# Product-key retrieval: candidate lists of 112 sums taken two at a time, row pairs dealt out anew, and the end of the kernel cut into tiles

### What is the reference?

```python
    q = (xt @ w_pq).reshape(n_tok, PEER_HEADS, 2, PEER_HALF).astype(jnp.float32)
    s1 = jnp.einsum('thc,kc->thk', q[:, :, 0], sub_keys1.astype(jnp.float32))   # 8 heads, 128 keys
    s2 = jnp.einsum('thc,kc->thk', q[:, :, 1], sub_keys2.astype(jnp.float32))
    v1, i1 = lax.top_k(s1, PEER_TOPK)                                           # 16 of 128
    v2, i2 = lax.top_k(s2, PEER_TOPK)
    cand = (v1[..., :, None] + v2[..., None, :]).reshape(n_tok, PEER_HEADS, PEER_TOPK * PEER_TOPK)
    sc, ic = lax.top_k(cand, PEER_TOPK)                                         # 16 of 256
    e1 = jnp.take_along_axis(i1, ic // PEER_TOPK, axis=-1)
    e2 = jnp.take_along_axis(i2, ic % PEER_TOPK, axis=-1)
    experts = (e1 * PEER_KEYS + e2).reshape(n_tok, PEER_HEADS * PEER_TOPK)
    gate = jax.nn.softmax(sc, axis=-1).reshape(n_tok, PEER_HEADS * PEER_TOPK).astype(h.dtype)
    # for every token
    act = jax.nn.gelu(jnp.einsum('tkd,td->tk', u_tab[ec], xc), approximate=False)
    y = jnp.einsum('tk,tkd->td', gc * act, v_tab[ec])
    # behind both: h = LN2(ALPHA * h + y)
```

### What was edited?

Selections are made for two heads at a time, with their instructions interleaved. Of the 16 x 16 sums only the first four rows and, of the other twelve, the first four columns are formed: 112. The keys are found by one exclusive-or of 16-bit codes and a minimum, in place of a comparison and a product of 32 bits. Pairs move: six more in the attention output, six more in the product stage (now four or five behind each joint selection), ten fewer in the scatter stage, two fewer in the second half of the table sums. The statistics of the norms behind the output projection are taken per block of 256 columns, and the inverse deviation takes fewer steps. The last three blocks of the second table are summed output half by output half, and each half is worked up and stored by itself. The kept input of the dense tiles is fetched eight blocks before the end in place of behind the last. ScalarE's places for its share of the work follow the new dealing.

```diff
-YO_PAIRS, TAIL_PAIRS = 44, 48
-TOP_PAIRS = 8
+YO_PAIRS, TAIL_PAIRS = 48, 54
+TOP_PAIRS = 36
 NORM_PAIRS = 6
-REST_PAIRS = 30
-TOP_LATE, TOP_SOON, LATEST = 46, 53, 116
-X_PAIRS = (22, 0)
+REST_PAIRS = 8
+SHARE_AFTER = 5
+STEP_PAIR = 2
+TOP_ROWS, TOP_COLS = 4, 4
+CANDS = TOP_ROWS * TOPK + (TOPK - TOP_ROWS) * TOP_COLS
+KEY_BITS, ROW_BITS = 7, 11
+X_PAIRS = (12, 0)
 V_PAIRS = (100, PAIRS_IN - TAIL_PAIRS - NORM_PAIRS - TOP_PAIRS - REST_PAIRS - sum(X_PAIRS) - 100)
 SUM_FROM = TAIL_PAIRS + NORM_PAIRS + TOP_PAIRS + REST_PAIRS - LAG
 SUMMED = range(SUM_FROM, SUM_FROM + X_PAIRS[0])
...
+LAST = 3
+OUT_CHUNKS = D // CHUNK
...
-TOP_PAIR = {TOPK * (s - 2) + TOP_AT: s for s in range(2, GN)}
-TOP_PAIR = {TOP_LATE if s == 4 else TOP_SOON if s == 5 else TOPK * 5 if s == 7 else LATEST if s == 8 else p: s for p, s in TOP_PAIR.items()}
+TOP_PAIR = {6: 2, 55: 4, 74: 6, 117: 8, 134: 10, 166: 12, 198: 14}
...
-HELD, EXP_AT = 48, 40
+HELD, EXP_AT = 48, 57
+TOP_FROM, TOP_END = 4, 54
+BACK_AT = KEYS - 8
...
-        return max(0, YO_PAIRS * (n - FIRST_TOPS) // (YO_UNITS - 1 - FIRST_TOPS))
+        return max(0, min(YO_PAIRS, YO_PAIRS * (n - FIRST_TOPS) // (YO_UNITS - 2 - FIRST_TOPS)))
...
+        cand = early[:, 0:STEP_PAIR * CANDS].rearrange("p (s c) -> p s c", s=STEP_PAIR)
+        pick = early[:, 256:768].bitcast(U16).rearrange("p (s x k a) -> p s x k a", s=STEP_PAIR, x=2, k=TOPK)
...
+        found = early[:, 768:800].bitcast(U16).rearrange("p (s x k) -> p s x k", s=STEP_PAIR, x=2)
+        codes = early[:, 800:832].bitcast(U16).rearrange("p (s x k) -> p s x k", s=STEP_PAIR, x=2)
+        wanted = early[:, 832:848].bitcast(U16).rearrange("p (s k) -> p s k", s=STEP_PAIR)
...
+                if e == BACK_AT:
+                    sp.wait_ge(u_used, GN * TOPK)
+                    sp.wait_ge(h_out, 16)
+                    sp.dma_start(h_back, h_kept.rearrange("p (r d) -> p r d", r=GT)).then_inc(h_in, 16)
...
-            sp.wait_ge(u_used, GN * TOPK)
-            sp.wait_ge(h_out, 16)
-            sp.dma_start(h_back, h_kept.rearrange("p (r d) -> p r d", r=GT)).then_inc(h_in, 16)
...
+            def last_sums():
+
+                for e in range(KEYS - LAST, KEYS):
+                    pe.wait_ge(vt_landed[e % TAB_RING], 16 * (e // TAB_RING + 1))
+                for r in range(GT):
+                    for half in range(2):
+                        for e in range(KEYS - LAST, KEYS):
+                            last = table_sum(e, r, half)
+                        last.then_inc(y_full, 1)
...
-            for e in range(KEYS):
+            for e in range(KEYS - LAST):
                 table_sums(e)
...
+            last_sums()
...
-                for _ in range(3):
-                    c.link(nc.vector.tensor_tensor(rs[:, 3, at_n], rs[:, 2, at_n], rs[:, 2, at_n], ALU.mult))
-                    c.link(nc.vector.tensor_tensor(rs[:, 3, at_n], rs[:, 3, at_n], rs[:, 0, at_n], ALU.mult))
-                    c.link(nc.vector.tensor_scalar(rs[:, 4, at_n], rs[:, 3, at_n], -0.5, 1.5, ALU.mult, ALU.add))
-                    c.link(nc.vector.tensor_tensor(rs[:, 2, at_n], rs[:, 2, at_n], rs[:, 4, at_n], ALU.mult))
+                for old, new in ((2, 4), (4, 2), (2, 4)):
+                    c.link(*[nc.vector.scalar_tensor_tensor(
+                        out=rs[:, 3, r:r + 1], in0=rs[:, old, r:r + 1], scalar=rs[:, 5, r:r + 1],
+                        in1=rs[:, old, r:r + 1], op0=ALU.mult, op1=ALU.mult) for r in tiles])
+                    c.link(nc.vector.scalar_tensor_tensor(out=rs[:, new, at_n], in0=rs[:, 3, at_n], scalar=1.5,
+                                                          in1=rs[:, old, at_n], op0=ALU.add, op1=ALU.mult))
...
+                    wait_done(dve, key)
+                    column_stats(h_tile(tile), r, n, OUT_CHUNKS)
...
             def first_norm(g):
-                wait_done(dve, ("WO", g, 3, len(GROUPS[g]) - 1))
-                layer_norm(h_tile, list(GROUPS[g]), c, gain_in, 64, h1_ready)
-
...
+                c.wait()
+                inverse_deviations(list(GROUPS[g]), OUT_CHUNKS)
+                dve.wait_ge(gain_in, 64)
+                for r in GROUPS[g]:
+                    normalised(h_tile(r), r, slice(0, D), h1_ready)
+
...
+                        if r == 1:
+                            dve.wait_ge(dve_step, replaced[n])
+                        c.add(nc.vector.max(v12[:, i, x, top], src))
+                        known.append(c.value())
+                    for (i, x, src), value in zip(halves, known):
+                        dve.wait_ge(dve_step, value)
+                        c.add(nc.vector.max_index(i12[:, i, x, top], v12[:, i, x, top], src))
+                    for i, x, src in halves if r == 0 else ():
+                        c.add(nc.vector.match_replace(src, v12[:, i, x, top], src, LOWEST))
+                        replaced.append(c.value())
+
+            def top_pairs(first):
+
+                steps = slice(first, first + STEP_PAIR)
+                c.wait()
+                wide = cand[:, :, 0:TOP_ROWS * TOPK].rearrange("p s (a b) -> p s a b", a=TOP_ROWS)
+                narrow = cand[:, :, TOP_ROWS * TOPK:CANDS].rearrange("p s (a b) -> p s a b", b=TOP_COLS)
+                c.add(nc.vector.tensor_tensor(
+                    wide, v12[:, :, 0, 0:TOP_ROWS].unsqueeze(3).broadcast_to([P, STEP_PAIR, TOP_ROWS, TOPK]),
+                    v12[:, :, 1, :].unsqueeze(2).broadcast_to([P, STEP_PAIR, TOP_ROWS, TOPK]), ALU.add))
+                c.add(nc.vector.tensor_tensor(
+                    narrow, v12[:, :, 0, TOP_ROWS:TOPK].unsqueeze(3).broadcast_to([P, STEP_PAIR, TOPK - TOP_ROWS, TOP_COLS]),
+                    v12[:, :, 1, 0:TOP_COLS].unsqueeze(2).broadcast_to([P, STEP_PAIR, TOPK - TOP_ROWS, TOP_COLS]), ALU.add))
+                summed = c.value()
+                c.add(nc.vector.tensor_tensor(codes, i12[:], iota_z[:].unsqueeze(1).broadcast_to([P, STEP_PAIR, 2, TOPK]),
+                                              ALU.add))
+                dve.wait_ge(dve_step, summed)
...
+                    known = []
+                    for i in range(STEP_PAIR):
+                        c.add(nc.vector.max(best[:, first + i, top], cand[:, i, :]))
+                        known.append(c.value())
+                    for i in range(STEP_PAIR):
+                        dve.wait_ge(dve_step, known[i])
+                        c.add(nc.vector.max_index(pos[:, i, top], best[:, first + i, top], cand[:, i, :]))
+                    for i in range(STEP_PAIR if r == 0 else 0):
+                        c.add(nc.vector.match_replace(cand[:, i, :], best[:, first + i, top], cand[:, i, :], LOWEST))
                     c.wait()
-
...
-                c.link(nc.vector.tensor_tensor(cand, v12[:, 0, :].unsqueeze(2).broadcast_to([P, TOPK, TOPK]),
-                                               v12[:, 1, :].unsqueeze(1).broadcast_to([P, TOPK, TOPK]), ALU.add))
-                flat = lambda t: t.rearrange("p a b -> p (a b)")
-                for r in range(2):
-                    lo, hi = 8 * r, 8 * r + 8
-                    src = flat(cand if r == 0 else candb)
-                    c.link(nc.vector.max(best[:, s, lo:hi], src))
-                    c.add(nc.vector.max_index(pos[:, lo:hi], best[:, s, lo:hi], src))
-                    if r == 0:
...
+                c.link(nc.vector.scalar_tensor_tensor(out=wanted, in0=skip, scalar=0.0, in1=place, op0=ALU.max,
+                                                      op1=ALU.add))
+                for i in range(STEP_PAIR):
+                    c.add(nc.vector.tensor_tensor(
+                        pick[:, i], codes[:, i].unsqueeze(2).broadcast_to([P, 2, TOPK, TOPK]),
+                        wanted[:, i].unsqueeze(1).unsqueeze(3).broadcast_to([P, 2, TOPK, TOPK]), ALU.bitwise_xor))
+                c.wait()
+                rows = lambda t: t.rearrange("p s x k -> p (s x k)")
+                into = found if first < GN else keys_raw[:, first - GN:first - GN + STEP_PAIR]
+                c.add(nc.vector.tensor_reduce(rows(into), pick.rearrange("p s x k a -> p (s x k) a"), AX.X, ALU.min))
...
-                c.link(nc.vector.tensor_scalar(ab[:, 0, :], pos[:], 4, None, ALU.logical_shift_right),
-                       nc.vector.tensor_scalar(ab[:, 1, :], pos[:], TOPK - 1, None, ALU.bitwise_and))
-                c.link(nc.vector.tensor_tensor(
-                    pick.rearrange("p x k a -> p (x k) a"),
-                    ab[:].rearrange("p x k -> p (x k)").unsqueeze(2).broadcast_to([P, 2 * TOPK, TOPK]),
-                    iota_f[:].unsqueeze(1).broadcast_to([P, 2 * TOPK, TOPK]), ALU.is_equal))
-                c.link(nc.vector.tensor_tensor(
-                    pick, pick, i12[:].unsqueeze(2).broadcast_to([P, 2, TOPK, TOPK]), ALU.mult))
...
                 tail_unit(key)
-                if FIRST_TOPS - 4 < n <= FIRST_TOPS:
-                    half = n - (FIRST_TOPS - 3)
-                    (top_pairs if half % 2 else top_halves)(half // 2)
```

(91 more changed lines are left out.)

94 lines of the change are left out of this document (43 added, 51 removed).

### What did one profiled run look like?

One profiled execution on the slowest core, in us unless ns is written; L12 is line 12 of the kernel. 1 busy time (PEld: TensorE's weight loads), 2 busy tenths in 40 slices (PEclk: granted clock), 3 DMA queues, 4 the chain that ended last, 5 costly groups with the idle time before them and its releaser, 6 DMA issues.

```text
span 1757.1 us, 18670 instructions
## 1 busy us (share of the span) xinstructions
PE 1667.0 (95%) x6844; PEld 1168.2 (66%) x6844; DVE 1195.2 (68%) x2485; ACT 241.5 (14%) x499; POOL 633.5 (36%) x536
## 2 busy tenths in 40 slices
PE   7999999989999779999998999999999999999996
PEld 6788878977555566888787666666666666344442
DVE  4443167121479779999887998886966777866666
ACT  1301034101112001211211221101101001000000
POOL 2000000000147713112664444656546645575340
PEclk9999999999999889999999999999999999999998
DMA  8615300874589967566998889999999999999995
GB/s 285 203 50 150 102 12 1 258 240 138 179 292 352 395 224 258 185 202 204 404 409 330 256 275 320 410 409 409 409 410 410 410 409 409 399 409 409 409 390 195
DMA packets 211623, 510.53 MB, mean 291 GB/s; under 512 B 14488, under 2 KB 109721, under 8 KB 210213
## 3 DMA queue, kind: packets, MB, share of 16 engines
q0 software_dynamic: 74672, 271.55, 40.5%
q1 hardware_dynamic: 136860, 237.79, 38.2%
HBM read 497.71 MB, written 16.29 MB: 293 GB/s over the span
## 4 chain that ended last, share of the span: by engine, by line
PE 68%; DVE 18%; DMA 9%; issue 3%; POOL 1%; ACT 1%; SPq 0%; DVEq 0%; ACTq 0%
PE ps L692 68%; DMA arena<-in_v_tab_dram 4%; DMA arena<-in_v_tab_dram,experts 2%; DVE arena L1477 2%; DVE arena L1503 2%; DVE arena L1462 2%; DVE i L1396 1%; DMA arena<-in_w_in_dram 1%; DMA arena<-in_w_mem_kv_dram 1%; DVE pos L1411 1%; DVE v L1395 1%; DVE best L1410 1%; PE ps L704 1%; DVE arena L1466 1%; DVE arena L1543 1%
## 5 line engine op out<-in xcount | busy, mean ns | idle before, releaser
L692 PE MATMUL ps<-arena 128*128 128x256 f32 (+7 forms) x5784 | 1476.8, 416 | 46.1 <-issue 9.2
L692 PEld LDWEIGHTS ps<-arena 128*128 128x128 f32 (+2 forms) x5784 | 1004.1, 188 | 506.0 <-issue 270.3
L654 POOL DMA_INDIRECT arena<-in_u_tab_dram,experts x256 | 328.6, 1284 | 740.2 <-DVE dots L1477 421.6
L1477 DVE CUSTOM_DVE_ANT_0 arena<-arena 128x1024 f32<-128x1024 f32 x256 | 311.8, 1222 | 86.0 <-DMA arena<-in_u_tab_dram,experts 85.6
L1503 DVE SCALAR_TENSOR_TENSOR arena<-arena,coef 128x1024 f32<-128x1024 f32 x232 | 298.9, 1288 | 101.4 <-DMA arena<-in_v_tab_dram,experts 100.5
L666 POOL DMA_INDIRECT arena<-in_v_tab_dram,experts x256 | 294.5, 1150 | 166.3 <-DVE arena L1503 98.9
L975 ACT ACTIVATE arena<-ps 128x256 f32<-128x256 f32 (+2 forms) x212 | 88.9, 426 | 658.7 <-PE ps L692 624.3
L975 ACT ACTIVATE arena<-ps,bT 128x128 f32<-128x128 f32 (+2 forms) x68 | 36.5, 537 | 297.8 <-PE ps L692 297.8
L1360 DVE TENSOR_TENSOR arena<-arena,ps 128x128 f32<-128x128 f32 (+1 forms) x32 | 13.3, 417 | 81.4 <-PE ps L692 69.5
L692 PE MATMUL ps<-hT_low,w_high 128*128 128x512 f32 x160 | 63.2, 395 | 0.6 <-DVE hT_low L1242 0.6
L692 PE MATMUL ps<-hT_high,w_high 128*128 128x512 f32 x160 | 62.8, 392 | 0.0
(11 more groups left out here) (134 smaller groups left out, 806.5 us busy)
## 6 DMA issues: line engine op xcount, KB each, us to landing
arena<-in_u_cols_dram SPq DMA_DIRECT2D x128, 512.0 KB, 6.8
arena<-in_v_tab_dram SPq DMA_DIRECT2D x128, 512.0 KB, 6.8
arena<-in_w_in_dram SPq DMA_DIRECT2D x37, 1024.0 KB, 5.5
arena<-in_w_o_dram SPq DMA_DIRECT2D x8, 1024.0 KB, 12.2
arena<-in_w_pq_dram SPq DMA_DIRECT2D x8, 1024.0 KB, 5.2
gates_kept<-arena SPq DMA_DIRECT2D x16, 512.0 KB, 5.2
arena<-gates_kept SPq DMA_DIRECT2D x8, 1024.0 KB, 11.2
beta_copies<-beta_rows SPq DMA_DIRECT2D x1, 4608.0 KB
```

Source lines behind the costliest of these rows:

```text
L654: nc.gpsimd.indirect_dma_start(out=u_ring[:, n % ROWS, :], out_offset=None, in_=u_tab[0], in_offset=bass.IndirectOffsetOnAxis(ap=experts[: ...
L692: return nc.tensor.matmul(dst, lhsT, rhs, start=start, stop=stop, skip_group_check=True)
L1477: nc.vector.tensor_tensor_reduce(row, row, h[:, GATHER[s // HEADS], :], 1.0, 0.0, ALU.mult, ALU.add, dots[:, s % 2, k:k + 1]).then_inc(u_u ...
```

### How fast was the old version?

| what | before |
|---|---|
| time, median of 3 (lowest, highest) | 1760.88 us (1758.01, 1762.47) |
| the profiled execution's own time, span | 1759.2 us, 1757.1 us |
| busy PE, DVE, ACT, POOL | 1667.0, 1195.2, 241.5, 633.5 us |
| moved | 510.53 MB, 291 GB/s on average |
| chain that ended last | PE 68%, DVE 18%, DMA 9%, issue 3% |
| DVE in 660 to 890 us: groups of 18 selections | 149.5 us together |
| DVE in 860 to 940 us | 54.3 of 80 us busy |
| PE in 500 to 650 us | 133.6 of 150 us busy |

### What happened to the run time?

New time over old: 1.0052, so slower.

| what | before | after |
|---|---|---|
| time, median (lowest, highest), 7 runs each, side by side | 1760.88 us (1755.63, 1765.15) | 1768.57 us (1766.19, 1772.95) |
| ratio, 95% interval | | 1.0052 (1.0039 to 1.0065) |
| span of the profiled execution | 1757.1 us | 1769.6 us |
| busy PE, DVE, ACT, POOL | 1667.0, 1195.2, 241.5, 633.5 us | 1652.2, 1139.1, 221.0, 628.1 us |
| chain that ended last | PE 68%, DVE 18%, DMA 9% | PE 78%, DMA 13%, DVE 6% |

A forecast was written before the change was run, and what follows sets the result against it. VectorE was taken to bound the product and scatter stages, TensorE and full transfers the stretch from 1077 to 1498 us. Terms 30 + 13 + 3 + 4 - 5 = 45 us less gave 1716 us, range 1697 to 1736 us.

The forecast's parts named there:

- six pairs more in the attention output cost 5 us: Attention-output stage: six more pairs go where transfers already stand at 0.97; 5 us lost.
- VectorE limits the product stage, so 30 us are won: Product stage: VectorE's pairs and selections fall from 268 to 250 us; with less waiting and a shorter norm, 30 us sooner.
- The selection's price: Selections on VectorE: fewer sums, one 16-bit exclusive-or and shared small steps bring each from 8.3 to 6.2 us, an estimate.
- The scatter stage: Scatter stage, VectorE at 19.8 of 20 us: ten dot products fewer give 13 us.
- The second half of the table sums: Second half of the table sums: two pairs fewer, less the kept input fetched there, give 3 us.
- The wait ahead of the joined sums: End: the last table's slot comes free only when the joined sums are due, putting some 3.5 us of transfer ahead.
- The part behind the last product: End: the 16.5 us behind the last product shrink to about 9 us; 4 us net after the last table's transfer.
- The way to the other side: 16-bit passes no faster, early pairs delay weights 15 us, 36 pairs starve the product stage: 1770 us; slower given 0.03.
- The norm: Ahead of the product stage: norm about 5 us shorter, by 2.5 us of statistics per two tiles and six fewer small steps.

### Why the forecast of 45 us less was wrong

The kernel was forecast at 1716 us, 45 us faster, and became 7.7 us slower (1768.57 against 1760.88 us, ratio 1.0052). Between the profiled executions it is 12.5 us slower, 57.5 us off the forecast: 25 us of that lie in the product stage with the norm ahead of it, 17 us ahead of the output projection, 12 us in the second half of the table sums with the end, and 3 us in the scatter stage.

**The main cause.** The change puts 48 gathered pairs ahead of VectorE's work on the last attention-output product, where 41 stood. The output projection cannot start before that work. In this stretch the transfer engines are full (1.04 of their time, 397 GB/s) and GpSimd issues row after row, so a pair comes every 3.4 us and not every 2.5 us. The kernel before has the same rhythm there (18 to 19 pairs from 560 to 620 us, 18 after), and by 600 us VectorE had done 41 dot products before and 42 after: 41 were enough for the old dealing, and the new one had six to go. TensorE finished its last product at 595 us and stood still until 622 us; before, it stood still for 6.8 us and the projection started at 600 us. With the old dealing of these pairs alone put back, the projection started at 601.0 us and the kernel took 1754.0 us (ratio to the kernel before 0.9959, 0.9935 to 0.9982). With 45 pairs instead of 48 ahead of that product it started at 605.6 us and the kernel took 1755.0 us (0.9974, 0.9961 to 0.9987), all selections as changed. The same dealing put into the old kernel started the projection at 615.3 us and took 1771.0 us (1.0063, 1.0047 to 1.0079). So 15.6 us of the 22.4 us come of the dealing by itself. The other 6.8 us are two pairs by which the changed kernel's stream is behind at 600 us (42 dot products against 44 in the old kernel with that dealing). With 45 pairs instead of 48 ahead it is 44 again, with the joint selections in place; why the changed kernel loses the two is not shown.

**The step "six pairs more in the attention output cost 5 us".** This was the term with the wrong size: 22.4 us. The forecast saw that transfers stood at 0.97 there and put the loss at 5 us without a working. It counted the six pairs more of the whole stage. Ahead of the last product there are seven more, because the new formula also ends one unit earlier; and it did not ask which instruction of TensorE waits behind them. Seven pairs at 3.4 us are 24 us, near the 22.4 measured.

**The step "VectorE limits the product stage, so 30 us are won".** This failed as a mechanism and was the largest term. TensorE is busy 267.6 of the stage's 276.7 us before (table products, eight query products of 5.3 us each, and the products of queries and keys) and 268.4 of 273.1 us after; the forecast added up VectorE's 268 us and not TensorE's. Before, TensorE waited only 3.6 us for VectorE, for the gates ahead of the transposed keys. After, it did not wait there, and the stage is 3.6 us shorter. Five kernels show it: 277 us before, 273 us after, 274 us with six pairs more, 271 us in the old kernel with six pairs fewer, and 277 us in the changed kernel with 34 us of VectorE work added. A VectorE busy 47.7 of 50 us was no proof that it was the limit, as TensorE stood at 50.0 of 50 us in the same stretch. Near the end, from 860 to 940 us, VectorE was busy 64.3 of 80 us (the table of the kernel before has 54.3, which is a slip). Making VectorE cheaper could give back only what TensorE waited for it.

**The selection's price.** Right: 6.2 us forecast, 6.3 us measured, against 8.3 us for one selection. The saving went into VectorE's idle time, 37.8 us of it in one wait for ScalarE's exponential late in the product stage.

The 16-bit pass was not faster per element than the 32-bit one: 688 ns for 512 elements, against 692 ns. The one-hot product of this kernel, 16-bit too, does 1024 elements in 687 ns. Beside the operation they differ in the operand: the exclusive-or reads one of its two inputs with the same element repeated innermost. The Trainium skill, "VectorE: DVE Perf Modes", section "What auto-detection actually checks", says that the engine takes the mode in which a two-input operation gives two results a cycle if every tensor is 16-bit with step one in either direction. By that rule this pass falls out and the one-hot product does not, and the two measured times agree with it; no run here changed the operand alone.

**The scatter stage.** Right in kind: 13 us forecast for ten dot products fewer, 10.1 us measured (138.4 to 128.3 us). In the stage VectorE has 11.4 us less to do (125.2 to 113.8 us busy), and waits 3.8 us in place of 0.9 for the transposed keys. It stays the fullest engine, 19.8 of 20 us from 1020 to 1040 us.

**The second half of the table sums.** Forecast 3 us shorter, measured 9.4 us longer. The two pairs fewer are not seen. TensorE's waits for table columns from 1490 us on add up to 14.2 us against 8.0 before, and the two long ones that are new are each followed by a stretch at the lower clock, worth 1.7 and 1.8 us: 9.7 us in all. One is the fetch of the kept input between the table blocks, counted only as bytes: TensorE waits 2.7 us, and the granted clock behind the wait was 0.57 for 4 us. The other is the wait ahead of the joined sums, below. With two blocks joined and the fetch moved to a place where the gathered rows are over, that wait was 0.39 us and the clock stayed at full speed (2.4 GHz); the kernel took 1761.3 us, where two joined blocks without this took 1764.1 us.

**The wait ahead of the joined sums.** Right: 3.5 us forecast, 4.55 us measured. The last block's place in the ring of three comes free only when the sums that need it are due. With two blocks joined it was 1.2 us and the kernel took 1764.1 us against 1768.6 us. What was not forecast is the clock behind it, granted at 0.62 for 3.6 us, another 1.8 us. The part behind the last product fell from 16.5 to 11.9 us, 4.6 of the 7.5 us forecast, so that joining three blocks lost more than it gave: 6.3 us of wait and slow clock against 4.6 us. With two joined, 1.2 us of wait stood against 2.9 us.

**The way to the other side.** The forecast named one, with 1770 us and a small chance: the 16-bit passes run no faster, the six early pairs delay the weights by 15 us, and the dense pairs starve the product stage. The time came out near it, and the first part held. The others did not, so the match is largely luck: the first weights of the projection had landed at 596.3 us while it started at 622, held by VectorE's order of work, and TensorE's waits for table columns in the product stage were 4.6 us against 5.4 before.

**The norm.** 5 us were forecast; projection and norm together became 1.1 us shorter. The new dealing puts a pair between the last block of the projection and the norm, 2.3 us on VectorE in the place of the statistics. With the old early pairs back this stretch took 58.5 us against 62.1 us before, 3.6 us less.

**Open.** Whether GpSimd's issue (1.34 to 1.40 us a row on average from 560 to 620 us, 0.94 us at other times) or the transfer engines set the rhythm of 3.4 us a pair: no run separates them. In the kernel before GpSimd had 4.9 us of waits for VectorE in that stretch and the rhythm was the same, which speaks for the transfers. Where the changed kernel loses two pairs ahead of 530 us is open, too, and so is the spread over 20 us of the kernel with the old dealing put back.

### What carries over to other kernels?

Work that is dealt out between the steps of another engine's chain is priced by the last instruction that the other engine waits for: count what stands ahead of that one, at the rate the busiest resource allows there. Where two engines are both nearly full, a saving on one gives back no more than the other waited for it: before it is counted, add up the other's work in the same stage, all products of it, and look for its waits. A joined end needs a free place in the ring, and a prefetch a gap in the transfers: where a buffer comes free only with the work that needs it, set the wait against what the overlap gives (here 6.3 against 4.6 us).

### What did the runs show of the hardware?

- A wait of TensorE of 2.7 us was followed by 4 us at a granted clock of 0.57, and one of 4.55 us by 3.6 us at 0.62; one of 0.39 us and one of 1.50 us were followed by full speed. The first two cost 1.7 and 1.8 us beyond their own length.
- An issue of a row gather on GpSimd took 0.94 us at its shortest. While the transfer engines were at 1.04 of their time, from 560 to 620 us, the four groups of the two kernels had means of 1.12 to 1.40 us, with 0.30 us between issues.
- A 16-bit pass of VectorE with an innermost repeated operand took as long per element as a 32-bit one (688 and 692 ns for 512), where a 16-bit product without one did 1024 elements in 687 ns.
